# Neighbourhood attention: turning the probabilities by a product with the diagonal of their inverse sums

**Trace summary.** The page is one execution under the profiler, slowest core; times in us unless marked ns, Lnnn a source line. Parts: engine busy times, 40 slices in busy tenths (PEclk is TensorE's granted clock), DMA queues, the critical chain, the costliest instruction groups (busy, mean ns, idle before and its releaser), DMA issues.

```text
span 2274.2 us, 30058 instructions
## 1 busy us (share of the span) xinstructions
PE 2104.3 (93%) x11774; PEld 1735.1 (76%) x11774; DVE 1183.4 (52%) x2119; ACT 751.0 (33%) x1221; POOL 641.6 (28%) x820
## 2 busy tenths in 40 slices
PE   6887999988889999999999988889988889999999
PEld 4576888866667888888888867778866658878887
DVE  4467613558874667166526566662358864212212
ACT  4234223456653311111111233322355644212222
POOL 1200311220002233333333421131221004555555
PEclk9999999999999999999999999999899989999999
DMA  7300332110002233233323210010111002223223
GB/s 283 102 7 32 120 116 83 38 37 19 10 10 66 75 112 121 84 112 112 102 94 120 85 57 19 19 58 29 47 38 37 10 10 71 96 93 97 97 93 102
DMA packets 76242, 165.58 MB, mean 73 GB/s; under 512 B 5192, under 2 KB 46664, under 8 KB 75088
## 3 DMA queue, kind: packets, MB, share of 16 engines
q1 hardware_dynamic: 75728, 163.28, 21.4%
q10 hardware_dynamic: 384, 0.47, 0.1%
HBM read 161.63 MB, written 2.10 MB: 72 GB/s over the span
## 4 chain that ended last, share of the span: by engine, by line
PE 79%; DVE 9%; ACT 5%; issue 5%; POOL 1%; DMA 1%; PEld 0%; SPq 0%; PEldq 0%; DVEq 0%; ACTq 0%; POOLq 0%
PE psum L1054 22%; PE psum L1056 21%; PE psum L1055 21%; PE psum L1613 1%; DVE naptlo L1986 1%; POOL wlo L517 1%; PE psum L1253 1%; PE psum L1136 1%; PE psum L1162 1%; DMA wm<-w_mod 1%; PE psum L1105 1%; PE psum L1382 1%; PE psum L1368 1%; PE psum L1319 1%; PE psum L1194 1%
## 5 line engine op out<-in xcount | busy, mean ns | idle before, releaser
L517 POOL TENSOR_TENSOR wlo<-raw,whi 128x256 fp32r<-128x256 f32 x816 | 641.4, 817 | 1624.5 <-ACT whi L542 1624.5
L1054 PE MATMUL psum<-hhi,whi 128*128 128x512 f32 (+1 forms) x1640 | 588.5, 359 | 24.9 <-DVEq L1813 12.6
L1055 PE MATMUL psum<-hlo,whi 128*128 128x512 f32 (+1 forms) x1640 | 580.1, 354 | 0.0
L1056 PE MATMUL psum<-hhi,wlo 128*128 128x512 f32 (+1 forms) x1640 | 580.0, 354 | 0.0
L542 ACT ACTIVATE whi<-raw 128x1024 fp32r<-128x1024 f32 x204 | 215.5, 1059 | 928.7 <-PE psum L1056 928.2
L1054 PEld LDWEIGHTS psum<-hhi,whi 128*128 128x128 f32 x1640 | 313.7, 191 | 75.6 <-issue 17.0
L1056 PEld LDWEIGHTS psum<-hhi,wlo 128*128 128x128 f32 x1640 | 313.0, 191 | 42.9
L1055 PEld LDWEIGHTS psum<-hlo,whi 128*128 128x128 f32 x1640 | 313.6, 191 | 40.8 <-issue 0.5
L2415 DVE TENSOR_TENSOR ffuf<-ffsa,psum 128x768 f32<-128x768 f32 (+1 forms) x44 | 36.1, 820 | 335.6 <-ACT ffsa L1005 328.9
L2400 DVE SCALAR_TENSOR_TENSOR ffmacc<-wm,csil,ffmacc 128x256 f32<-128x256 f32 x336 | 189.6, 605 | 10.4 <-DVE ffmacc L2400 5.3
L1054 PE MATMUL psum<-uhi,whi 128*128 128x512 f32 (+1 forms) x528 | 189.1, 358 | 2.6 <-DVE ulo L2419 1.5
(11 more groups left out here) (326 smaller groups left out, 3367.6 us busy)
## 6 DMA issues: line engine op xcount, KB each, us to landing
raw<-w_stream SPq DMA_DIRECT2D x204, 512.0 KB, 3.7
wm<-w_mod SPq DMA_DIRECT2D x80, 512.0 KB, 4.2
wm<-w_mod SPq DMA_DIRECT2D x8, 1024.0 KB, 17.7
xres<-x_t SPq DMA_DIRECT2D x8, 384.0 KB, 6.4
out<-xres SPq DMA_DIRECT2D x8, 256.0 KB, 2.2
consts<-c_f SPq DMA_DIRECT2D x1, 353.0 KB, 7.9
narpb<-rpb ACTq DMA_DIRECT2D x2, 120.0 KB
mlmask<-c_gate ACTq DMA_DIRECT2D x2, 108.0 KB
```

Source lines behind the costliest of these rows:

```text
L517: nc.gpsimd.tensor_tensor(wlo[:, q % 2, c:c + UW // 4], raw[:, q % RAW, c:c + UW // 4], whi[:, q % 2, c:c + UW // 4], ALU.subtract).then_i ...
L1054: mm(dst, ah, bh, start=first, stop=False)
L1055: mm(dst, ah, bl, start=False, stop=False)
L1056: return mm(dst, al, bh, start=False, stop=last)
```

**Timings so far.**

| | before |
|---|---|
| time, median of 3 runs | 2276.22 us (2275.09 to 2277.04) |
| the profiled execution: its own time, its span | 2275.96 us, 2274.2 us |
| busy: TensorE, VectorE, ScalarE, GpSimd | 2104.3, 1183.4, 751.0, 641.6 us |
| mean granted TensorE clock | 0.974 |
| attention of a pair, in the span | 113.2 to 153.9, 182.2 to 223.2, 1379.6 to 1413.7, 1444.5 to 1478.6 us |

**Task.**

```python
def attend(q, k, v, scale):
    s = jnp.einsum('bqhd,bkhd->bhqk', q, k).astype(jnp.float32) * scale
    p = jax.nn.softmax(s, axis=-1).astype(v.dtype)
    return jnp.einsum('bhqk,bkhd->bqhd', p, v)
...
    # neighbourhood_attention, one row of the grid:
        s_loc = jnp.einsum('bchd,brcjhd->bhcrj', q_r, k_w).astype(jnp.float32) * NA_SCALE + bias
        s_ctx = jnp.einsum('bchd,bkhd->bhck', q_r, k_ctx).astype(jnp.float32) * NA_SCALE
        s = jnp.concatenate([s_loc.reshape(B, H, GRID_W, n_loc), s_ctx], axis=-1)
        p = jax.nn.softmax(s, axis=-1).astype(v.dtype)
        return (jnp.einsum('bhcrj,brcjhd->bchd', p_loc, v_w)
                + jnp.einsum('bhck,bkhd->bchd', p_ctx, v_ctx))
```

**Patch.** The diagonal of a step's inverse sums, built by VectorE as before, is now the moving operand of the product that turns the probabilities, so that they leave it turned and normalised; the turn waits for the inverse sums in place of the exponentials. The product of ones with the diagonal is gone, and with it the copy and the multiplication of the block's output, which is split straight from PSUM. TensorE takes the scores of a step one step earlier, VectorE forms remainders one step later, and ScalarE takes the exponentials of a step ahead of the rounding of the step before it.

```diff
--- before.py
+++ after.py
@@ -136,7 +136,7 @@
                      bias=a("nabias", [P, NA_HEADS, 16, GRID_W]),
                      ohi=a("naohi", [P, 2, TOK], fp32r), olo=a("naolo", [P, 2, TOK], fp32r),
                      rb=a("narpb", [P, 4 * NA_HEADS * NDR]))
-            d.update(p=a("nap", [P, 2, TOK]), s2=a("nas2", [P, 2, 512]), dg=a("nadg", [P, 2, P]), of=a("naof", [P, 256]))
+            d.update(p=a("nap", [P, 2, TOK]), s2=a("nas2", [P, 2, 512]), dg=a("nadg", [P, 2, P]))
             with ExitStack() as s:
                 d.update(sq=sb("nasq", [P, TOK], fp32, s), r=sb("nar", [P, TOK], fp32, s), t=sb("nat", [P, TOK], fp32, s))
             d.update(pthi=a("napthi", [P, 2, TT, 256], fp32r), ptlo=a("naptlo", [P, 2, TT, 256], fp32r))
@@ -205,7 +205,7 @@
         r_done, t_done, h_hi, h_lo = sem("r_done"), sem("t_done"), sem("h_hi"), sem("h_lo")
         s_ps, s_nmx, s_exp, s_rs = (sem(x) for x in ("scores", "negmax", "exps", "inv_rowsum"))
         t_ps, pt_hi, pt_lo = sem("probsT"), sem("probsT_hi"), sem("probsT_lo")
-        inv_ps, pv_ps, o_lo = sem("inv_rows"), sem("pv"), sem("o_lo")
+        pv_ps, o_lo = sem("pv"), sem("o_lo")
         x_free = sem("x_free")
         ff_free = sem("ff_free")
         ff_sa, ff_uf, ff_uhi = sem("ff_silu"), sem("ff_prod"), sem("ff_uhi")
@@ -679,9 +679,9 @@
                       ACT.Copy).then_inc(pt_hi, 1)
 
                 for n, st in enumerate(steps):
+                    exp_of(*st)
                     if n:
                         hi_of(*steps[n - 1])
-                    exp_of(*st)
                 hi_of(*steps[-1])
 
 
@@ -1246,25 +1246,19 @@
                     ins.then_inc(s_ps, 1)
 
                 def turn(h, s, b, blk, qt, nk):
-                    pe.wait_ge(s_exp, s + 1)
+                    pe.wait_ge(s_rs, s + 1)
                     if s >= 1:
                         pe.wait_ge(pt_lo, s)
                     for k in range(nk):
-                        ins = nc.tensor.transpose(psum_pair(psum, 2)[:, P * k:P * k + P],
-                                                  S["p"][:, s % 2, P * k:P * k + P], ident)
+                        ins = mm(psum_pair(psum, 2)[:, P * k:P * k + P], S["p"][:, s % 2, P * k:P * k + P],
+                                 S["dg"][:, s % 2, :], start=True, stop=True)
                     ins.then_inc(t_ps, 1)
-
-                def inverse(h, s, b, blk, qt, nk):
-
-                    pe.wait_ge(s_rs, s + 1)
-                    if b >= 2:
-                        pe.wait_ge(o_lo, b - 1)
-                    mm(bank(6 + b % 2)[:, 256 + P * qt:256 + P * qt + P], ones, S["dg"][:, s % 2, :],
-                       start=True, stop=True).then_inc(inv_ps, 1)
 
                 def values(part, h, s, b, blk, qt, nk):
                     if part == 0:
                         pe.wait_ge(pt_lo, s + 1)
+                        if b >= 2:
+                            pe.wait_ge(o_lo, b - 1)
                     for k in (range(nk // 2), range(nk // 2, nk))[part]:
                         vh, vl = vt(h, k)
                         ins = mm3(bank(6 + b % 2)[:, 0:256], vh, vl, S["pthi"][:, b % 2, k, :],
@@ -1273,17 +1267,16 @@
                         ins.then_inc(pv_ps, 1)
 
                 N = len(steps)
+                scores(*steps[0])
                 for n in range(N + 3):
-                    if n < N:
-                        scores(*steps[n])
+                    if n + 1 < N:
+                        scores(*steps[n + 1])
                     if 1 <= n < N + 1:
                         turn(*steps[n - 1])
                     if n >= 3 and steps[n - 3][4] == 1:
                         values(1, *steps[n - 3])
-                    if 2 <= n < N + 2:
-                        inverse(*steps[n - 2])
-                        if steps[n - 2][4] == 1:
-                            values(0, *steps[n - 2])
+                    if 2 <= n < N + 2 and steps[n - 2][4] == 1:
+                        values(0, *steps[n - 2])
 
 
             def ml_pe(l, full):
@@ -1974,7 +1967,7 @@
 
                     dve.wait_ge(s_exp, s + 1)
                     if s >= 2:
-                        dve.wait_ge(inv_ps, s - 1)
+                        dve.wait_ge(t_ps, s - 1)
                     st = stat[:, s % 2, :]
                     if kind == "na" and blk:
                         seq(V.tensor_tensor(st[:, 4:5], st[:, 4:5], st[:, 5:6], ALU.add))
@@ -1992,10 +1985,7 @@
                     dve.wait_ge(pv_ps, b + 1)
                     rows, cols_ = slice(64 * (h % 2), 64 * (h % 2) + 64), slice(256 * blk, 256 * blk + 256)
                     dst_hi, dst_lo = dst(h)
-                    of = S["of"][rows, :]
-                    seq(V.tensor_copy(of, bank(6 + b % 2)[rows, 256:512]))
-                    seq(V.tensor_tensor(of, bank(6 + b % 2)[rows, 0:256], of, ALU.mult))
-                    split(dst_hi[rows, cols_], dst_lo[rows, cols_], of).then_inc(o_lo, 1)
+                    split(dst_hi[rows, cols_], dst_lo[rows, cols_], bank(6 + b % 2)[rows, 0:256]).then_inc(o_lo, 1)
                     dve.wait_ge(o_lo, b + 1)
 
                 N = len(steps)
@@ -2004,7 +1994,8 @@
                         max_of(*steps[n])
                     if 1 <= n < N + 1:
                         rs_of(*steps[n - 1])
-                        lo_of(*steps[n - 1])
+                    if 2 <= n < N + 2:
+                        lo_of(*steps[n - 2])
                     if n >= 4 and steps[n - 4][4] == 1:
                         o_of(*steps[n - 4])
 
```

**Estimate beforehand.** With VectorE nearly setting the pace before, the prediction took the turn-rounding-remainder loop and TensorE's work as both tight afterwards. A loss of 2.3 us in each of four stretches, 9 us, little hidden, gave 2284 us, between 2275 and 2292.

**Outcome.** New time over old: 1.0053, so slower.

The changed kernel takes 2289.94 us, the median of 4 runs (2287.01 to 2295.83), against 2276.63 us before in the same comparison; the ratio is 1.0053, with a 95% interval of 1.0034 to 1.0071. It is slower by about half a per cent.

The account below looks back on a forecast made before the run.

Parts of the forecast that it names:

- the product takes two passes a tile: Turn of the probabilities on TensorE: an fp32 product takes two passes, so six tiles become twelve passes, 1.54 us.
- the loop then sets the pace: Turn, rounding 0.81, remainder 0.96, next turn, closed by one PSUM pair: 3.5 us a full step with 0.15 of hand-overs.
- the 0.5: Added loss of 0.5 us a stretch, because TensorE's own work in a full step also comes to about 3.5 us.
- its 1.4: Loss of 1.4 us over seven full steps of a layer 1 stretch: 24.4 us against 23.1 before.
- The start of a stretch: The first turn waits for the inverse sums and is longer: about 1.2 us lost a stretch.
- The end of a stretch: Tail of a stretch, without VectorE's copy and multiplication of the block's output: 0.8 us saved.
- layer 0 loses about as much as layer 1: Layer 0, where small context steps stay with VectorE, comes out near the same 2.3 us a stretch.
- The sum: Four attention stretches at 2.3 us each: 9 us lost, little of it hidden since barriers close each stretch.
- The way to the other side: VectorE's relief and later remainders spare steps their waits, saving 2 us a stretch: 2268 us; chance of faster 0.14.

**Why the prediction was right in its direction and its sum fell short.**

**The main cause.** The change makes the kernel slower because the turn of the probabilities became twelve passes on TensorE in place of six, inside the loop of turn, rounding and remainder. With six passes put back and nothing else changed (and the division left out), the kernel took 2272.73 us in place of 2289.94, and the four stretches of attention took 144.3 us in place of 168.6. The twelve passes thus cost 24.3 us between these two profiled executions, of which 19.5 lie in the steps, where both run at the full clock; by the medians it is 17.2 us. What the change won elsewhere is less than that: with six passes the stretches are 7.8 us below the 152.1 of the kernel before.

The parts of the four stretches, summed, from the timelines (start: first scores to first remainder; steps: first to last remainder; end: last remainder to the next stage):

| kernel | start | steps | end | sum, us |
|---|---|---|---|---|
| before | 18.5 | 112.7 | 21.0 | 152.1 |
| orders alone, old turn | 25.8 | 119.6 | 21.0 | 166.5 |
| changed, but six passes | 25.1 | 101.3 | 18.0 | 144.3 |
| changed | 29.8 | 120.8 | 18.0 | 168.6 |

Read downwards, the new orders cost 14.4 us; taking out the inverse product and the multiplication gives 22.2 back; the six further passes of a turn cost 24.3, of which 19.5 in the steps and 4.7 at the starts. A part of the 4.7 is the clock: three of the four first turns ran wholly or in part at half the clock after the change (1.05, 2.13 and 2.77 us, where turns of their size at the full clock took 0.68 and 1.58), and none did with six passes.

**That the product takes two passes a tile** was right. The turn of six tiles was put at 1.54 us, by the spacing of the old inverse product; it took 1.57 to 1.58. The Trainium skill, "FP8 and Floating Point Precision", section TensorE Precision Notes, says that a true FP32 product takes four passes through the array. The trace agrees, if each of the two records of a tile is two such passes: the records of the turn, 128 columns each, are 0.12 us apart ((1.58 - 0.28) / 11, where 0.28 us is the length of one record), as far as records of 256 columns of the rounded type (two of the values in the last stretch start at 1475.05 and 1475.17 us).

**That the loop then sets the pace, at 3.5 us a full step,** was right; it measured 3.56. The prediction held TensorE's own work to be as tight and added 0.5 us a stretch for it. As tight it was in the middle steps: from 1476.37 to 1479.93 us its turn, values and scores follow each other with no wait. But it added nothing: in the last steps of a stretch, where no scores are left to do, the step stays the same. The timeline of the kernel after:

```profile
1487.06 1.58 PE L1253 MATMUL psum<-nadg,nap 128*128 128x128 f32 x12 [0.93 <-DVE naptlo L1979]
...
1490.63 0.57 PE L1253 MATMUL psum<-nadg,nap 128*128 128x128 f32 x3 [0.93 <-DVE naptlo L1979]
```

1490.63 - 1487.06 is 3.57 us with 0.93 us of waiting for the remainder in it. TensorE's work fits into the loop; the loop sets the step. For the steps of a stretch 1.4 + 0.5 us were forecast and 1.9 to 2.3 measured. That the 0.5 was needed is luck: the loop took 3.56 us and not 3.5, since the hand-overs came to 0.22 us where 0.15 was put and the turn to 1.57 or 1.58 where 1.54 was, and seven steps of that are 0.4 us. (Seven steps of 3.5 are 24.5 us, not the 24.4 of the prediction; its 1.4 goes with 24.5.)

**The start of a stretch was mis-sized.** The prediction gave 1.2 us for a first turn that is longer and waits for the inverse sums. Measured were 2.06, 3.03, 3.04 and 3.20 us in the four stretches, 11.3 together where 4.8 were forecast: this term holds most of the shortfall. It left two things out. First, the order: the scores of the third step go ahead of the first turn, and the first remainder stands behind the maxima of that step. With the new orders alone the starts were already 7.4 us longer. Second, the clock: in three of the four stretches TensorE's granted clock fell to the lower of its two levels behind its wait for the first exponentials, and the longer turn ran there. The timeline of the last stretch after the change:

```profile
1463.17 0.50 PE L1054 MATMUL psum<-nakhi,naqhi 128*128 128x512 f32 x1 [1.96 <-ACT nap L667]
...
1464.49 2.77 PE L1253 MATMUL psum<-nadg,nap 128*128 128x128 f32 x12
```

The twelve passes took 2.77 us here and 1.57 in the steps behind. The kernel before meets the low clock in such a place too, but with six passes: its second turn in this stretch took 1.54 us in place of 0.87. The wait alone does not settle it: with six passes put back TensorE waited 2.0 us at this place, and the clock stayed at 1.00.

**The end of a stretch** was right: 0.8 us were to be saved, and 0.71 to 0.78 were.

**That layer 0 loses about as much as layer 1** was right: 3.24 and 4.33 us against 4.58 and 4.33.

**The sum.** 9 us were forecast, 2.3 a stretch; 16.5 us lie in the stretches of the two profiled executions, 4.1 each, and the medians differ by 13.3. The 9 us on 2276.2 would give 2285 us, of which the forecast of 2284 took a little as hidden. The measured 2289.94 us lies 6 us above it, inside the stated range of 2275 to 2292. Something was hidden that no term named: behind the first pair of each layer the changed kernel was 1.6 us faster, twice, as the granted clock stayed at 1.00 there; no run tells whether that is the change's doing.

**The way to the other side** was that VectorE's relief and the later remainders would save 2 us a stretch. It exists, and the twelve passes cover it: with six passes, in a kernel that leaves the division out, 7.8 us, 1.95 a stretch, were won, and the ratio to the kernel before was 0.9980 (0.9968 to 0.9992). The prediction's sum has no term for the new orders, and none for the relief but the 0.8 us at the end; together they are worth 7.8 us, apart 14.4 lost and 22.2 won. The orders without the product made the kernel slower (2295.34 us), since the starts are longer and VectorE's sums then wait for the inverse product; the product with the old orders made it far slower (2382.91 us), since each turn then waits for the sums of its own step.

**What stays open.** The changed kernel was also 2.6 us later at a point ahead of the first stretch, and times and stretches agree only within some microseconds: with the first turn moved the kernel took 2295.73 us and with the orders alone 2295.34, with 173.0 and 166.5 us of stretches. What causes those few microseconds stays open. That a second PSUM buffer for the turned probabilities would loosen the loop was not tried.

**What to carry to other kernels.**

A product that replaces a transpose and takes a multiplication along is not free of cost: count its passes, and ask whether it stands in a loop of engines that one buffer closes, for there each further pass counts in every step (0.73 us in the steps shown, 0.60 on average in layer 1), and what it saves on another engine shows only as far as that loop leaves room. When orders of work change with an operation, price them together and apart: here the orders cost 14.4 us without the product and save 89.7 us with it (258.3 against 168.6 us of stretches). A pipeline that is made one step deeper is paid for at every start (7.4 us over four starts here), and a short stretch between barriers starts often.

**What the runs showed of the hardware.**

In the last stretch after the change TensorE stood idle for 1.96 us, up to 1463.17; about 0.9 us later its granted clock fell to the lower of its two levels, and a turn of twelve passes took 2.77 us there, 1.57 at the full clock. The windows of the two turns, from their first pass to the next product:

```profile
core 0: us, PE busy (x) PEld busy (x) DVE busy (x) ACT busy (x) POOL busy (x), PEclk, DMA share, GB/s
...
1464.49:1466.90 2.41, 2.41 (x13) 2.41 (x13) 1.76 (x7) 0.00 (x0) 0.00 (x0) 0.50 0.00 0
1472.81:1474.14 1.33, 1.33 (x12) 1.33 (x13) 1.24 (x6) 0.02 (x1) 0.00 (x0) 1.00 0.00 0
```

As long a wait at the same place, 2.0 us, was followed by no fall where the turn had six passes. With the product in the old orders, where TensorE waits about 2 us in each step, the mean granted clock of a stretch was 0.80 to 0.85. The Trainium skill, "TensorE: Matmul & The Clock Gate", section Wait — 56ns, not 53.3ns?, names 1.2 GHz for the cold array and 2.4 GHz for the warm one. The trace agrees in the granted clock, 0.50 throughout the slow turn and 1.00 in the other; the turn itself became 2.77 / 1.57 = 1.8 times as long.

VectorE's conversion of 64 x 256 elements took 0.41 us from PSUM in the changed kernel and 0.28 us from SBUF in the kernel before (201.40 and 1473.76 us in the two timelines), so that splitting straight from PSUM gave back 0.13 us of the 0.83 that the copy and the multiplication had taken.
